# Where eight conditioning steps run in a two-layer decoder step: in the first mixer's heads, or later in the routing and in the gate arithmetic

## The chip, the cores and the metric

The kernel runs on one core of a Trainium2 chip. Its time is the device time of one execution in microseconds; where several runs are given, their median. The engines are named TensorE (PE in the profile), VectorE (DVE), ScalarE (ACT), GpSimd (POOL) and SyncE (SP); the last two mostly start transfers here. TensorE's clock has two levels, 1.2 and 2.4 GHz, and the profile gives the granted clock as a share of the higher one.

## The reference

One inference step of a decoder with two layers, for a prompt of 512 tokens and 8 samples of 8 tokens (576 tokens in all), width 1024, all in float32. Each layer has a mixer and a mixture of experts; both are conditioned by shifts, scales and gates that come from a vector c, one for the prompt and one for each sample:

```python
cmod = jax.nn.silu(c)
for l in range(DEPTH):
    mod = cmod @ p['w_ada'][l] + p['b_ada'][l]
    sh1, sc1, g1, sh2, sc2, g2 = [u[:, None, :] for u in jnp.split(mod, 6, axis=-1)]
    h = rmsnorm(x, p['norm_g'][l, 0]) * (1 + sc1) + sh1
    ...
    x = x + g1 * mix
    h = rmsnorm(x, p['norm_g'][l, 1]) * (1 + sc2) + sh2
    x = x + g2 * hier_moe(h, p['moe_wrg'][l], p['moe_brg'][l], p['moe_wre'][l], p['moe_bre'][l],
                          p['moe_w1'][l], p['moe_w3'][l], p['moe_w2'][l])
```

The mixer of layer 0 is a gated linear recurrence with 8 heads (queries, forget gates, values and output gates are projections of h; a chunked scan; a norm over each head; an output projection). The mixer of layer 1 is an mLSTM with 4 heads of 512, whose gates come from a convolved projection. The experts: 16 of them, two for each token, chosen by a group and then within the group.

`w_ada` holds 1024 x 6144 numbers for each layer. The product with cmod is what the document calls the conditioning. It is needed in pieces: the first third of a layer's columns holds sh1 and sc1, the second g1 and sh2, the last sc2 and g2.

## The kernel before, in words

Activations are kept transposed: 128 features on the partitions, 576 tokens along the free dimension, so a layer's input is eight tiles of 128 x 576. All weights but a few come through a ring of eight slots of 128 x 1024 (512 KB). SyncE walks a fixed list of sources (`ring_sources`, line 105) and loads entry n as soon as entry n - 8 has been used; TensorE raises the semaphore `slot_used` after the last matmul on a slot. The order of the list and TensorE's own program, written out by hand, are what sets the order of the work. Each engine runs its instructions in order and waits on counting semaphores.

The conditioning of a layer is cut into three groups of 2048 columns, so there are six groups, 0 to 5. A step (`ada_step`, line 597) takes four ring slots, one for each 512 columns of a group, each holding 256 of the 1024 input rows, and does eight matmuls into the four quarters of one PSUM bank (line 604; the profile counts two records for each). Four steps make a group. In group 0, ahead of everything else, the four steps sum in PSUM. The other five groups are done by 20 steps that each close their sum; VectorE copies the first step's bank into a row buffer `modrow` (line 1733) and adds the other three (line 1736). Later four transposes (line 623) turn a row buffer, and `modulation` on VectorE (line 1601) adds the bias and writes the shifts, scales and gates.

Sixteen of the 20 steps are spread over the eight heads of the first mixer, two to each; the last four ("tail") run around the last head's scan. In the program of TensorE the heads overlap by one. While VectorE and ScalarE work on head h (`elementwise`, `exponentials`), TensorE does for head h + 1 the projections of gates, queries and output gate (`project`, line 582), the first step, then for head h the raw scores (lines 713 to 720), for head h + 1 the values (`values`, line 696), the second step, and for head h the scan (lines 728 to 758) and the head's norm (line 594). The bank pairs 0 (banks 0 and 1) and 1 (banks 2 and 3) are shared by the projections and the steps and are handed back by `pair_free`; the first step of a head writes bank 2, the second bank 0. On VectorE the second step's addition stands in `scan` ahead of the product Vx (line 1759) and of the causal mask (line 1762).

After the heads come the output projection with the residual (`gated`), then the routing of the first experts (`moe(0)`): the sums of squares for the norm (line 651), the eight normed tiles and the logits (line 831), transposes of the tokens (line 841), which ScalarE copies out and GpSimd stores to memory (`h_rows`), the choice of experts on VectorE, ranks (lines 856 to 867), slot lists (lines 879, 880), and a gather of each expert's token rows (GpSimd, line 447). Then 16 experts, each with six ring slots (lines 905 and 911). The second layer begins with a projection and convolution over 16 tiles; its gates are summed over the tiles and then worked out on four partitions of VectorE and ScalarE (lines 2112 to 2146, 1484 to 1490) while TensorE makes the first head's queries and keys (`queries_and_keys`) and turns the gate rows (lines 1081, 1085). The states of the samples come in by SyncE, the first of them read at line 1151.

Of the kernel before, what the change touches and what calls it, by code (L numbers as in the profile page):

```python
# [26 lines left out]
ALU = mybir.AluOpType  # L27
# [3 lines left out]
P = 128  # L31
# [33 lines left out]
ADA_STEPS = 20  # L65
N_ADA0, N_HGS = 16, 12 * H + 4 * (ADA_STEPS - 2 * H)
# [37 lines left out]

def ring_sources():
# [6 lines left out]
    step = iter(range(ADA_STEPS))  # L112

    def next_step():
        t = next(step)
        return ada_sources(1 + t // 4, t % 4)

    for h in range(H):
        out += [SLOTS["hg"] + 4 * h + q for q in range(3)] + next_step()
        out += [SLOTS["hg"] + 4 * h + 3] + next_step()  # L120
    at["tail"] = len(out)
    for _ in range(ADA_STEPS - 2 * H):
        out += next_step()
    for name, n in (("wo", N_WO), ("moe0", 0), ("xm", N_XM), ("z", N_Z), ("md", N_MD), ("moe1", 0)):
        at[name] = len(out)
        out += range(SLOTS[name], SLOTS[name] + n) if n else moe_sources(int(name[-1]))
    assert sorted(out) == list(range(NSLOT))
    return at, out
# [7 lines left out]
for _name, _n in (("ada", 2), ("hg", 6 * H), ("tail", ADA_STEPS - 2 * H), ("wo", DC), ("moe0", 0),  # L136
# [62 lines left out]
def build(nc, io):  # L199
    with ExitStack() as ctx:  # L200
# [28 lines left out]
        def carve(spec, start=0):  # L229
# [34 lines left out]
            ("slot_value", 2, 2 * TJ), ("wpart", 3 * TJ), ("wrest", 2 * TJ)])  # L264
# [31 lines left out]
        for name, *dims in (("P0", 512), ("P1", 384), ("P2", 256), ("P3", 128), ("Ps", 64), ("kb", 512),  # L296
# [25 lines left out]
            "ho_ready rs_h hsum_ready alone_ready raw_ready vr_full").split()  # L322
# [244 lines left out]
        def _(pe):  # L567
# [30 lines left out]
            def ada_step(rs, turns, p, si, first, final):  # L598

                for kk in range(2):  # L600
                    for j in range(4):
                        if kk == 0:
                            pe.wait_ge(slot_full[rs[j]], 16 * (turns[j] + 1))
                        mm = pe.matmul(ps[32 * j:32 * (j + 1), 2 * p, :], silc_wide[2 * si + kk],  # L604
# [5 lines left out]
            def ada_first(steps):  # L610

                for si in steps:
                    ns = [RING["ada"] + 4 * si + j for j in range(4)]
                    ada_step([n % R for n in ns], [n // R for n in ns], 0, si, si == 0, si == 3)

            def ada_head(at, freed, p, si):

                pe.wait_ge(pair_free[p].sem, freed)
                ada_step(*at, p, si, True, True)

            def turn_ada_rows(group, bank):
                for m in range(4):
                    mm = pe.transpose(ps[:, bank, P * m:P * (m + 1)], modrow[:, group, P * m:P * (m + 1)], ident)
                s["turned"].on(mm)

# [44 lines left out]
            def slot_of(u, i, k):  # L670

                n = RING["hg"] + 12 * u + k
                return n % R, 3 * i + n // R

            def project(u, i, norm=None):

                for q in range(3):
                    r, turn = slot_of(u, i, q)
                    feature_tile("hg", turn, [r], q % 2, 6 * i + (uh + 3 * u + q // 2), h_rhs, DC,
                                 norm if q == 0 else None)  # L680

            def mod_step(u, i, b):

                at = list(zip(*(slot_of(u, i, (3, 8)[b] + j) for j in range(4))))
                ada_head(at, 6 * i + (uh + 3 * u + b + 1), 1 - b, 2 * u + b)
# [14 lines left out]
            def tail_step(t):  # L700

                ns = [RING["tail"] + 4 * t + j for j in range(4)]
                ada_head(([n % R for n in ns], [n // R for n in ns]), USES["tail"] // 2 + t // 2, 1 - t % 2, t)
# [63 lines left out]
            mod_step(0, 0, 0)  # L767
            values(0, 0)
            mod_step(0, 0, 1)
            per = {used: 24, s["raw_scores"]: 2, s["scores_turned"]: 2, s["scored"]: 2, s["scored_s"]: 2, s["upd"]: 2, s["upd_s"]: 2, s["o_full"]: 4,  # L770
                   s["head_ss"]: 2}
# [10 lines left out]
            mod_step(1, last, 0)  # L782
            scores(0, last)
            values(1, last)
            mod_step(1, last, 1)
# [35 lines left out]

            def moe(layer):
# [1599 lines left out]
```

## Time and profile before

| what | value |
|---|---|
| median of 3 runs | 1926.96 us (1925.49 to 1933.54) |
| the profiled execution's own time | 1926.25 us |
| its span | 1923.4 us, mean granted clock 0.939 |
| TensorE busy | 1720.5 us, 89% |
| VectorE busy | 779.0 us, 40% |
| ScalarE busy | 372.5 us, 19% |
| GpSimd busy | 192.1 us, 10% |
| moved by transfers | 336.49 MB, mean 175 GB/s |
| line 604, all 24 conditioning steps | 384 records |

The first number is what the change is measured by. The span is the part of the execution that the profile sees, from the first to the last instruction. The busy share of TensorE is modelled, so that its waits say more than the share: a wait is idle time in front of an instruction, with what ended it. In the prediction's order the heads lie from 42 to 470 us, the output projection ends at 534, the routing at 571, the experts at 758, and the gate arithmetic of the second layer lies around 956 to 997.

### The profile page before, as it was taken

How to read it: one execution, taken by the hardware profiler on the slowest of the kernel's cores; microseconds unless marked ns; L12 is line 12 of the kernel's file. 1: busy time of each engine (PE TensorE's matmuls, PEld its weight loads, DVE VectorE, ACT ScalarE, POOL GpSimd, SP SyncE). 2: the span in 40 equal slices, each digit the busy share in tenths (PEclk: the TensorE clock that was granted, in tenths of full speed). 3: DMA queues.
4: the chain of work that ended last, by engine and by line, in shares of the span. 5: the costliest groups of instructions: out<-in, count | busy, mean ns of one | idle time of the engine just before them, and what ended most of it. 6: DMA issues, size and time to landing. Idle time of an engine off the chain costs nothing.

```text
span 1923.4 us, 24287 instructions
## 1 busy us (share of the span) xinstructions
PE 1720.5 (89%) x9648; PEld 1255.8 (65%) x9648; DVE 779.0 (40%) x1690; ACT 372.5 (19%) x614; POOL 192.1 (10%) x294
## 2 busy tenths in 40 slices
PE   5999999997969997799979999999998997889983
PEld 2777777774748886677753654645636775778863
DVE  1234344445252110666665654555554114221104
ACT  3212222222031111311121121311311002111111
POOL 0000000000011222000003003021040000122110
PEclk9999899998979999899979998999999998899996
DMA  8444444444238998411117319155082122679923
GB/s 347 156 154 145 143 154 154 154 155 187 75 115 282 381 364 312 168 56 55 50 54 266 146 44 343 34 180 225 22 321 91 66 68 91 206 263 370 365 88 148
DMA packets 95843, 336.49 MB, mean 175 GB/s; under 512 B 15824, under 2 KB 15824, under 8 KB 94976
## 3 DMA queue, kind: packets, MB, share of 16 engines
q1 hardware_dynamic: 63648, 234.13, 34.2%
q0 software_dynamic: 32096, 100.96, 14.2%
q8 instruction: 71, 1.16, 0.3%
q14 instruction: 28, 0.23, 0.0%
HBM read 281.78 MB, written 70.03 MB: 183 GB/s over the span
## 4 chain that ended last, share of the span: by engine, by line
PE 78%; DVE 9%; DMA 6%; ACT 3%; issue 2%; POOL 1%; DVEq 0%; SPq 0%; POOLq 0%; ACTq 0%
PE ps L582 30%; PE ps L905 13%; PE ps L911 6%; PE ps L696 4%; PE ps L594 3%; PE ps L1205 2%; PE ps L1126 2%; PE ps L604 2%; PE ps L917 2%; DMA out_mc_s<-ring 2%; DMA ring<-in_c 2%; PE ps L1178 2%; PE ps L1161 1%; PE ps L1151 1%; DMA arena<-y_rows 1%
## 5 line engine op out<-in xcount | busy, mean ns | idle before, releaser
L582 PE MATMUL ps<-hT,ring 128*128 128x288 f32 x1792 | 464.5, 420 | 15.2 <-ACT hT L1277 9.9
L582 PEld LDWEIGHTS ps<-hT,ring 128*128 128x128 f32 x1792 | 350.7, 197 | 121.6 <-issue 13.8
L905 PEld LDWEIGHTS ps<-arena,ring 128*128 128x128 f32 x2048 | 240.1, 196 | 21.0 <-issue 14.4
L905 PE MATMUL ps<-arena,ring 128*128 128x128 f32 x2048 | 241.3, 280 | 6.6 <-DVE arena L1900 5.3
L582 PE MATMUL ps<-arena,ring 128*128 128x288 f32 x768 | 188.4, 409 | 3.4 <-DVE arena L2298 3.4
L582 PEld LDWEIGHTS ps<-arena,ring 128*128 128x128 f32 x768 | 146.8, 191 | 44.6 <-DVE arena L2298 3.9
L1907 DVE TENSOR_TENSOR arena<-ps,arena 128x128 f32<-128x128 f32 x64 | 18.6, 291 | 283.6 <-ACT arena L1396 283.6
L911 PE MATMUL ps<-ring,arena 128*128 128x512 f32 x256 | 114.8, 592 | 0.0
L911 PEld LDWEIGHTS ps<-ring,arena 128*128 128x128 f32 x256 | 46.3, 190 | 46.9 <-issue 46.9
L696 PE MATMUL ps<-ring,hT 128*128 128x128 f32 (+1 forms) x640 | 73.7, 275 | 1.0 <-DVE arena L1733 1.0
L696 PEld LDWEIGHTS ps<-ring,hT 128*128 128x128 f32 (+1 forms) x640 | 71.7, 181 | 2.9 <-DVE arena L1733 1.9
L604 PE MATMUL ps<-ring,cols 128*32 128x512 f32 x384 | 58.1, 644 | 17.1 <-DMA ring<-in_wstream 16.9
L1655 DVE SCALAR_TENSOR_TENSOR xT<-ps,modt,xT 128x288 f32<-128x288 f32 x16 | 8.3, 517 | 151.0 <-PE ps L582 151.0
L543 POOL DMA_DIRECT2D out_mc_s<-arena x64 | 34.6, 541 | 320.1 <-DVE arena L2244 313.1
L1736 DVE TENSOR_TENSOR arena<-arena,ps 128x512 f32 (+1 forms) x15 | 10.3, 687 | 131.6 <-PE ps L604 131.5
L453 POOL DMA_INDIRECT y_rows<-arena,idx x32 | 31.8, 995 | 313.6 <-ACT arena L1388 313.6
L1396 ACT ACTIVATE arena<-ps 128x128 f32<-128x128 f32 x64 | 17.7, 277 | 227.3 <-PE ps L905 227.3
L1388 ACT ACTIVATE arena<-ps,arena 128x1024 f32<-128x1024 f32 x32 | 35.6, 1114 | 123.9 <-PE ps L911 123.9
L1178 PE MATMUL ps<-arena 128*128 128x512 f32 x128 | 59.2, 605 | 0.0
L2244 DVE SCALAR_TENSOR_TENSOR ring<-ring,xT,ps 128x512 f32<-128x512 f32 x64 | 43.5, 742 | 24.4 <-PE ps L1161 24.4
L1263 ACT ACTIVATE hT<-xT 128x576 f32<-128x576 f32 x24 | 15.6, 678 | 190.3 <-DVE xT L1659 185.7
L2084 DVE SCALAR_TENSOR_TENSOR arena<-arena,cols 128x512 f32<-128x512 f32 x96 | 45.5, 516 | 6.5 <-DVE arena L2082 2.1
(420 smaller groups left out, 2166.5 us busy)
## 6 DMA issues: line engine op xcount, KB each, us to landing
ring<-in_wstream SPq DMA_DIRECT2D x376, 512.0 KB, 5.7
ring<-in_c SPq DMA_DIRECT2D x32, 512.0 KB, 6.7
arena<-in_c SPq DMA_DIRECT2D x32, 512.0 KB, 7.2
out_mc_s<-arena POOLq DMA_DIRECT2D x64, 256.0 KB, 5.8
out_mc_s<-ring POOLq DMA_DIRECT2D x64, 256.0 KB, 6.4
arena<-in_wstream POOLq DMA_DIRECT2D x24, 512.0 KB, 9.5
arena<-y_rows POOLq DMA_DIRECT2D x8, 1024.0 KB, 8.3
arena<-in_hg POOLq DMA_DIRECT2D x8, 512.0 KB, 4.1
```

The costliest lines, as they stand in the source:

```text
L582: mm = pe.matmul(ps[:, 2 * p + half, 0:TH], ring[:, r, c * P:(c + 1) * P], rhs(k)[:, TH * half:TH * (half + 1)], start=(k == 0), stop=(k = ...
L594: mm = pe.matmul(ps[:, banks[half], 0:TH], lhs[k], rhs[k][:, TH * half:TH * (half + 1)], start=(k == 0), stop=(k == n - 1))
L604: mm = pe.matmul(ps[32 * j:32 * (j + 1), 2 * p, :], silc_wide[2 * si + kk], ring[:, rs[j], kk * 512:(kk + 1) * 512], start=(first and kk = ...
L696: mm = pe.matmul(dst, hT[:, c, P * j:P * j + m], ring[:, r, c * P:(c + 1) * P], start=(c == 0), stop=(c == DC - 1))
L905: mm = pe.matmul(ps[:, n // 2, P * (n % 2):P * (n % 2 + 1)], w[:, P * c:P * (c + 1)], rows[:, c, :], start=(c == 0), stop=(c == DC - 1))
L911: mm = pe.matmul(ps[:, bank + half, :], hid[:, f, :], w[:, 512 * half:512 * (half + 1)], start=(f == 0), stop=(f == FT - 1))
L917: mm = pe.transpose(ps[:, 2 + c // 4, P * (c % 4):P * (c % 4 + 1)], rows[:, P * c:P * (c + 1)], ident)
L1126: mm = pe.matmul(ps[0:m, bank, 0:hi - P * j], ml["kz"][:, i, P * j:P * j + m], ml["q"][:, i, P * j:hi], start=(i == 0), stop=(i == HT - 1))
L1178: mm = pe.matmul(of_cp, ml["ktok"][:, j, P * k:P * (k + 1)], ml["vtok"][:, j, MD * h:MD * (h + 1)], start=(j == 0), stop=(j == 3))
L1205: mm = pe.matmul(ps[:, 2 * p, P * j:TP], lhs, weighted[j], start=(j == 0), stop=(j == 3), skip_group_check=True)
L2084: ins = stt(dst, src, w, dst, ALU.mult, ALU.add)
L2244: s["c_done"].on(stt(C[:, k, :], C[:, k, :], mx["wcb"][:, TS * b + TS - 1:TS * (b + 1)], ps[:, 4 + k, :], ALU.mult, ALU.add))
```

## The change

Eight of the sixteen steps leave the heads. A head keeps one step, which now takes two 512-column tiles of the first layer's groups 1 and 2 and two quarters of their input rows; VectorE adds the two halves after the turn (`head_modulation`). Group 3, the first third of the second layer, takes the tail's four steps. Group 4 runs in four steps within the first routing: ahead of the sums of squares, behind them, behind the transposes of the tokens, and behind the slot lists. Group 5 runs in the gate arithmetic: two steps ahead of the first queries and keys, two behind them. In both late groups the four steps sum in one PSUM bank (5 and 6), ScalarE copies the bank once, four transposes turn it, and VectorE adds the bias. The ring's list has the sixteen slots of group 4 between the output projection and the first experts, and those of group 5 between the second layer's first projection and its z slots. Some PSUM banks of the routing are renumbered (4 for the slot lists, 7 for the ranks, 2 in place of 4 for the transposed tokens).

```diff
     for h in range(H):
-        out += [SLOTS["hg"] + 4 * h + q for q in range(3)] + next_step()
-        out += [SLOTS["hg"] + 4 * h + 3] + next_step()
-    at["tail"] = len(out)
-    for _ in range(ADA_STEPS - 2 * H):
-        out += next_step()
-    for name, n in (("wo", N_WO), ("moe0", 0), ("xm", N_XM), ("z", N_Z), ("md", N_MD), ("moe1", 0)):
+        out += [SLOTS["hg"] + 4 * h + q for q in range(3)] + head_sources(h)
+        out += [SLOTS["hg"] + 4 * h + 3]
+    for name, n in (("tail", 3), ("wo", N_WO), ("late4", 4), ("moe0", 0), ("xm", N_XM), ("late5", 5), ("z", N_Z), ("md", N_MD), ("moe1", 0)):
...
+            def summed_step(phase, bank, si):
+
+                ns = [RING[phase] + 4 * si + j for j in range(4)]
+                ada_step([n % R for n in ns], [n // R for n in ns], bank, [si] * 4, si == 0, si == LATE_STEPS - 1)
...
                     project(1 - u, i + u)
-                    mod_step(1 - u, i + u, 0)
+                    mod_step(1 - u, i + u)
                     scores(u, i)
                     values(1 - u, i + u)
-                    mod_step(1 - u, i + u, 1)
                     scan(u, i)
...
+                late_step(layer, 0)
                 sums_of_added(nr)
+                late_step(layer, 1)
...
+                late_step(layer, 2)
+
+                rank, total = ps[:, 7, 0:TJ * NE], ps[:, 6, 0:NE]
...
+                s["inv_full"].on(by_slot(rows=ps[:, 4, 128:128 + 2 * NE], ready=2 * layer))
+                late_step(layer, 3)
+                if layer == 0:
+                    pe.wait_ge(s["late_rows"].sem, 1)
+                    turn_rows_of(mo["late"], 0)
...
             gate_sums()
+            summed_step("late5", 6, 0)
+            summed_step("late5", 6, 1)
...
             queries_and_keys(0)
+            summed_step("late5", 6, 2)
+            summed_step("late5", 6, 3)
+            pe.wait_ge(s["late_rows"].sem, 2)
+            turn_rows_of(mx["P0"], 7)
...
                 act.activation(mo["r1"], mo["r1"], ACT.Exp)
                 s["top_out"].on(act.activation(mo["s2"], mo["s2"], ACT.Exp))
+                if layer == 0:
+                    act.wait_ge(used, RING["late4"] + 4 * LATE_STEPS)
+                    s["late_rows"].on(act.copy(mo["late"], ps[:, 5, :]))
                 silu_set()
...
             act.wait_ge(x_kept, 16)
+            act.wait_ge(used, RING["late5"] + 4 * LATE_STEPS)
+            s["late_rows"].on(act.copy(mx["P0"], ps[:, 6, :]))
...
                 s["at_ready"].on(dve.tensor_copy(hg["ktw"][0:64, 4, :], ps[0:64, 5, P:2 * P]))
-                if ahead:
-                    head_rows(*ahead, 1)
                 dve.wait_ge(pair_free[1].sem, 3 * h + (uh + 3))
...
                 s["xw_ready"].on(ins)
+                if layer == 0:
+                    modulation(4, 0, 7)
...
             V.link(dve, tt(sum4, sum4, ident[:, 3 * BLK:4 * BLK], ALU.add))
+            modulation(5, 7, 8)
+            s["mod_read"].on(dve.tensor_copy(own4[0:BLK, :], own[0:BLK, 0:4]))
```

On TensorE, in the loop over the heads, from the scores of head h to the sample updates of its scan; first the kernel before (696 is the value projection of the next head, 604 the second step, 728 to 739 the scan).

```order
L720 MATMUL ps<-cols,arena 64x128
L690 REGISTER_ALU
L696 MATMUL ps<-ring,hT 128x128 x32
L696 MATMUL ps<-ring,hT 64x128 x8
L604 MATMUL ps<-ring,cols 32x512 x8
L728 MATMUL ps<-cols,arena 128x128 x4
L730 ISA
L731 ISA
L733 MATMUL ps<-arena 128x128 x4
L736 REGISTER_ALU
L739 MATMUL ps<-arena 128x512 x2
```

The same place in the changed kernel, whose lines are up to three further down (698 is the value projection, 731 to 742 the scan).

```order
L723 MATMUL ps<-cols,arena 64x128
L692 REGISTER_ALU
L698 MATMUL ps<-ring,hT 128x128 x32
L698 MATMUL ps<-ring,hT 64x128 x8
L731 MATMUL ps<-cols,arena 128x128 x4
L733 ISA
L734 ISA
L736 MATMUL ps<-arena 128x128 x4
L739 REGISTER_ALU
L742 MATMUL ps<-arena 128x512 x2
```

The second step is gone from between the value projection and the scan; nothing else moved there.

On TensorE in the routing of the changed kernel, from the last transposes of the conditioning rows (621) to the ranks (865); 603 is a late step, 652 the sums of squares, 838 the logits, 848 the transposes of the tokens.

```order
L621 MATMUL ps<-cols,arena 128x128 x4
L603 MATMUL ps<-ring,cols 32x512 x8
L652 MATMUL ps<-hT,cols 128x288 x4
L603 MATMUL ps<-ring,cols 32x512 x8
L838 MATMUL ps<-hT,cols 32x288 x16
L848 MATMUL ps<-cols,hT 128x128 x8
L855 MATMUL ps<-arena 128x20 x4
L855 MATMUL ps<-arena 64x20
L848 MATMUL ps<-cols,hT 128x128 x24
L848 MATMUL ps<-cols,hT 64x128 x8
L603 MATMUL ps<-ring,cols 32x512 x8
L865 MATMUL ps<-arena 128x64
```

Three of the four late steps are seen; the three rows of line 603 are new there, and the fourth stands behind the slot lists, ahead of the four transposes of the late rows and of the first expert.

On TensorE in the gate arithmetic of the changed kernel, from the gate sums (1046, 1047) to the turned gate rows (1100, 1104); 593 is the first head's queries and keys, 621 the transposes of the late rows.

```order
L1046 MATMUL ps<-arena 64x288
L1047 MATMUL ps<-arena 64x288
L603 MATMUL ps<-ring,cols 32x512 x16
L593 MATMUL ps<-arena 128x288 x16
L603 MATMUL ps<-ring,cols 32x512 x16
L621 MATMUL ps<-cols,xT 128x128 x4
L1100 MATMUL ps<-cols,arena 128x4 x4
L1100 MATMUL ps<-cols,arena 64x4
```

Before, the gate sums (1033, 1034) were followed at once by the queries and keys (594), and these by the turned gate rows (1081); the two rows of line 603 and the row of line 621 are new.

## Rows read from the trace of the kernel before

**Rows 1.** Page, the chain that ended last: shares of the span by engine

```profile
PE 78%; DVE 9%; DMA 6%; ACT 3%; issue 2%; POOL 1%; DVEq 0%; SPq 0%; POOLq 0%; ACTq 0%
```

**Rows 2.** Timeline, a head's second step and scan: start, us, engine, line, [idle <-releaser]

```profile
169.80 1.92 PE L604 MATMUL ps<-ring,cols 128*32 128x512 f32 x16
...
170.39 0.26 ACT L1321 COPY arena<-ps 64x128 f32<-64x128 f32 x1
...
171.66 0.66 PE L728 MATMUL ps<-cols,arena 128*128 128x128 f32 x4
...
172.57 1.21 DVE L1759 TENSOR_TENSOR arena<-arena,cols 64x1024 f32<-64x1024 f32 x1
173.71 0.68 DVE L1762 TENSOR_TENSOR arena<-ps,cols 128x512 f32<-128x512 f32 x1
...
174.44 1.13 PE L739 MATMUL ps<-arena 32*128 32x512 f32 x4 [1.23 <-DVE arena L1762]
```

**Rows 3.** Timeline of TensorE, the projection behind the first head's second step

```profile
82.57 23.54 PE L582 MATMUL ps<-hT,ring 128*128 128x288 f32 x96 [0.98 <-DVE arena L1736]
```

**Rows 4.** Timeline, the routing

```profile
536.54 1.24 PE L651 MATMUL ps<-hT,cols 128*128 128x288 f32 x4 [0.73 <-ACT hT L1263]
...
538.58 0.68 ACT L1272 ACTIVATE arena<-arena 128x576 f32<-128x576 f32 x1
...
540.83 0.69 DVE L1623 TENSOR_TENSOR hT<-xT,arena 128x512 f32<-128x512 f32 x1
...
544.44 5.80 PE L831 MATMUL ps<-hT,cols 128*32 128x288 f32 x32 [6.67 <-ACT hT L1277]
...
554.49 1.98 PE L841 MATMUL ps<-cols,hT 128*128 128x128 f32 x16 [0.23 <-ACT arena L1373]
...
558.84 0.32 DVE L1862 TENSOR_TENSOR arena<-arena,ps 128x160 f32<-128x160 f32 x1
```

**Rows 5.** Waits of TensorE from 565 to 760 us: total us, times, longest

```profile
PE ps L917 <- DMA arena<-h_rows,idx: 5.8, 1, 5.8
```

**Rows 6.** The chain that ended last, first experts: start, us, what, count

```profile
562.92 4.47 DMA arena<-h_rows,idx
...
570.71 9.57 PE ps L905 x64
...
595.35 7.14 PE ps L905 x64
...
606.80 7.14 PE ps L905 x64
```

**Rows 7.** DMA issues of the whole span: count, median us from issue to landing

```profile
arena<-h_rows,idx POOLq DMA_INDIRECT x32, 7.9
```

**Rows 8.** Timeline, the gate arithmetic and the first sample

```profile
967.50 1.17 PE L1034 MATMUL ps<-arena 128*64 128x288 f32 x2
...
972.39 10.87 PE L594 MATMUL ps<-arena 128*128 128x288 f32 x32 [3.72 <-DVE arena L2049]
...
974.71 0.64 ACT L1475 COPY arena<-ps 128x576 f32<-128x576 f32 x1 [8.77 <-PE ps L594]
...
986.48 1.15 ACT L1477 ACTIVATE arena<-ps 128x576 f32<-128x576 f32 x2
...
987.34 0.72 PE L1081 MATMUL ps<-cols,arena 4*128 4x4 f32 x10 [4.08 <-DVE arena L2146]
...
991.33 5.63 PE L1110 MATMUL ps<-arena 128*128 128x128 f32 x32
...
1019.76 1.06 PE L1151 MATMUL ps<-arena 128*32 128x512 f32 x8
```

**Rows 9.** Busy time by stretch (PE, PEld, DVE, ACT, POOL), granted clock, DMA share, GB/s

```profile
570.00:573.00 3.00, 2.29 (x10) 2.29 (x11) 0.66 (x1) 0.00 (x0) 0.98 (x1) 0.50 0.70 216
600.00:700.00 100.00, 100.00 (x694) 82.69 (x693) 22.20 (x54) 14.73 (x26) 20.29 (x23) 1.00 0.98 368
990.00:993.00 3.00, 3.00 (x26) 2.46 (x26) 0.00 (x0) 0.00 (x0) 0.00 (x0) 0.50 0.77 249
```

More of the change, by code:

```diff
@@ L102, in ada_sources, with head_sources @@
     return [SLOTS[f"ada{group // 3}"] + 4 * (4 * (group % 3) + j) + si for j in range(4)]
+def head_sources(h):
+    return [SLOTS["ada0"] + 4 * (4 + 2 * (h // 2) + g // 2) + 2 * (h % 2) + g % 2 for g in range(4)]
 def ring_sources():
@@ L111, in ring_sources @@
     at["hg"] = len(out)
[L112 to L116, printed above, removed]
     for h in range(H):
-        out += [SLOTS["hg"] + 4 * h + q for q in range(3)] + next_step()
-        out += [SLOTS["hg"] + 4 * h + 3] + next_step()
-    at["tail"] = len(out)
-    for _ in range(ADA_STEPS - 2 * H):
-        out += next_step()
-    for name, n in (("wo", N_WO), ("moe0", 0), ("xm", N_XM), ("z", N_Z), ("md", N_MD), ("moe1", 0)):
-        at[name] = len(out)
-        out += range(SLOTS[name], SLOTS[name] + n) if n else moe_sources(int(name[-1]))
+        out += [SLOTS["hg"] + 4 * h + q for q in range(3)] + head_sources(h)
+        out += [SLOTS["hg"] + 4 * h + 3]
+    for name, n in (("tail", 3), ("wo", N_WO), ("late4", 4), ("moe0", 0), ("xm", N_XM), ("late5", 5), ("z", N_Z), ("md", N_MD), ("moe1", 0)):
+        at[name] = len(out)
+        if name in ("tail", "late4", "late5"):
+            for si in range(LATE_STEPS):
+                out += ada_sources(n, si)
+        else:
+            out += range(SLOTS[name], SLOTS[name] + n) if n else moe_sources(int(name[-1]))
     assert sorted(out) == list(range(NSLOT))
@@ L596, in wide, with ada_step @@
                 return mm
-            def ada_step(rs, turns, p, si, first, final):
+            def ada_step(rs, turns, bank, si, first, final):
                 for kk in range(2):
@@ L612, in ada_first, with turn_rows_of, turn_ada_rows @@
                 for si in steps:
[L613 to L621, printed above, removed]
+                    summed_step("ada", 0, si)
+            def summed_step(phase, bank, si):
+                ns = [RING[phase] + 4 * si + j for j in range(4)]
+                ada_step([n % R for n in ns], [n // R for n in ns], bank, [si] * 4, si == 0, si == LATE_STEPS - 1)
+            def turn_rows_of(rows, bank):
                 for m in range(4):
-                    mm = pe.transpose(ps[:, bank, P * m:P * (m + 1)], modrow[:, group, P * m:P * (m + 1)], ident)
+                    mm = pe.transpose(ps[:, bank, P * m:P * (m + 1)], rows[:, P * m:P * (m + 1)], ident)
                 s["turned"].on(mm)
+            def turn_ada_rows(n, bank):
+                turn_rows_of(modrow[:, n, :], bank)
             def block_sums(n, j):
@@ L700, in tail_step @@
             def tail_step(t):
[L702 to L703 removed]
+                ns, p = [RING["tail"] + 4 * t + j for j in range(4)], 1 - t % 2
+                pe.wait_ge(pair_free[p].sem, USES["tail"] // 2 + t // 2)
+                ada_step([n % R for n in ns], [n // R for n in ns], 2 * p, [t] * 4, True, True)
             def scores(u, pair):
@@ L851, in moe @@
                     turn_h(j)
-                rank, total = ps[:, 2, 0:TJ * NE], ps[:, 6, 0:NE]
+                late_step(layer, 2)
+                rank, total = ps[:, 7, 0:TJ * NE], ps[:, 6, 0:NE]
                 both = shaped(both_b, TJ, NE)
@@ L1597, in by_seq, with modulation @@
                 return ap.rearrange("p (b t) -> p b t", b=NB)
-            def modulation(group, bank):
+            def modulation(group, bank, turned):
                 layer, third = group // 3, group % 3
-                dve.wait_ge(s["turned"].sem, group + 1)
+                dve.wait_ge(s["turned"].sem, turned)
                 turned = ps[:, bank, :].rearrange("p (m j r) -> p m j r", m=4, j=4)[:, :, :, 0:NV]
@@ L1611, in modulation, with head_modulation @@
                     V.link(dve, stt(amod[:, layer, k], modt[:, layer, 24 * k + 8:24 * k + 16, :], 1.0, g, ALU.add, ALU.mult))
+            def head_modulation(i, bank):
+                dve.wait_ge(s["turned"].sem, i + 2)
+                turned = ps[:, bank, :].rearrange("p (m j a r) -> p m j a r", m=4, j=2, a=2)
+                of = slice(16 + 8 * i, 24 + 8 * i)
+                bias = col("bada", LAYERS, 48)[:, 0, of].rearrange("p (j m) -> p m j", m=4)
+                rows = modt[:, 0, of, :].rearrange("p (j m) r -> p m j r", m=4)
+                V.link(dve, tt(rows, turned[:, :, :, 0, 0:NV], bias.unsqueeze(3).broadcast_to([P, 4, 2, NV]), ALU.add))
+                V.link(dve, tt(rows, rows, turned[:, :, :, 1, 0:NV], ALU.add))
+                if i == 2:
+                    g = col("ng", LAYERS, 2, DC)[:, 0, 1, :].unsqueeze(2).broadcast_to([P, DC, NV])
+                    V.link(dve, stt(amod[:, 0, 1], modt[:, 0, of, :], 1.0, g, ALU.add, ALU.mult))
             def norm(n):
```

100 lines of the change are left out of this document (54 added, 46 removed).

## The prediction

> **What bounds the kernel now.** I read the chain that ended last first: TensorE carries 78% of it [rows 1], so a TensorE instruction that is taken off a busy stretch and put where TensorE waits anyway is worth its own length, and one that is moved from a wait to a wait is worth nothing. Then I went through the three stretches that the change touches in order of time, all engines together: one head, the routing, the gate arithmetic. Last I read TensorE's waits, the transfers and the granted clock in the stretches where steps arrive.
>
> In the heads the reader is to see that the second conditioning step of a head (line 604, sixteen records, 1.92 us) begins where the value projection ends, at 169.80, and that everything behind it is pushed back: the transposes to 171.66, VectorE's Vx (line 1759), which stands behind VectorE's own addition of the step's rows, to 172.57, the mask (line 1762) to 173.71, and TensorE's sample updates (line 739) to 174.44 after a wait of 1.23 us for that mask [rows 2]. In the routing TensorE waits 0.73, then 6.67 us [rows 4], and 5.8 us for the first gather [rows 5]. In the gate arithmetic it is idle from 968.67 to 972.39 and from 983.26 to 987.34 [rows 8].
>
> **The change part by part.** The total of matmuls and of loaded bytes stays; 8 of 24 steps change place, and their rows are summed in PSUM, so that eight additions on VectorE become two copies on ScalarE.
>
> *Heads, seven times.* Without the second step the transposes start at about 169.8. Vx needs the copied values, which ScalarE has done at 170.65 (170.39 + 0.26) [rows 2]; in place of 172.57 it can start at 170.72, 1.85 earlier, and with it the mask and line 739. From there the head runs as before, and the step stands between two links of the chain from head to head, so the next head starts 1.85 earlier too: 7 x 1.85 = 13.0. Bounds: at the least the old wait of 1.2 closes up, 7 x 1.2 = 8.6; if VectorE's addition (0.6 us and more in front of Vx) came off as well, 7 x 2.6 = 18. I take 1.85, the value that the rows give directly.
>
> *First head.* Ahead of the loop the second step stands alone before the next projection, which moreover waited 0.98 us for VectorE to read its bank [rows 3]. That bank is no longer written: 1.92 + 0.98 = 2.9. Together the heads give **-15.9** (between -11.5 and -21).
>
> *Routing, step 1 of 4* stands before the sums over the added squares. TensorE waits 0.73 before their second half, so they end 1.9 - 0.7 = 1.2 later. Their reader ScalarE has the scale ready at 539.26 (538.58 + 0.68), but VectorE comes to use it only at 540.83 [rows 4]: 1.6 of cover, so 0; without that cover 1.2. *Step 2* lies in the wait of 6.67 us before line 831: 0. *Step 3* starts when the last rows are turned (554.49 + 1.98 = 556.5) and ends at 558.4; the rank matmuls behind it are asked for by VectorE at 558.84 [rows 4], half a microsecond later: I take +0.25, between 0 and 1.9 (the whole step). *Step 4*, the copy on ScalarE and four transposes (1.9, or 3.8 at half clock, + 0.6 + 0.7) lie under the 5.8 us in which TensorE waits for the gather [rows 5]: 0.
>
> *The ring in the routing.* Sixteen half-megabyte loads now stand ahead of the first expert's. Before, eight expert slots lay ready when the routing ended; now four are requested when step 3 releases its slots (558) and four after step 4 (563). The first four fall on the last stores of the token rows, and the gather waits for those stores. The gather took 4.47 us from issue to landing with nothing beside it [rows 6]; the median of the 32 gathers, most of them beside a full ring, is 7.9 [rows 7]. So +0 to +3.4 for the gather, and I estimate as much as 2 more for the store ahead of it; I take +2.25. Here a rule speaks against the change: the Trainium skill, DMA: Bandwidth & Descriptors, "Issuing engines are not separate DMA queues", says that transfers started by different engines run on the same 16 engines and interleave, so that GpSimd's queue is no refuge from SyncE's loads; by it the gather goes to 7.9 us and the sum becomes 1.2 us worse. The routing in all: **+2.5** (0 to +6).
>
> *Gate arithmetic, steps 1 and 2* start at 968.67, where the gate sums end (967.50 + 1.17), and stand before the query and key tiles, which began at 972.39, so 3.7 us are free and the two need 3.8 at full clock, 7.6 at half. TensorE is at half there: a tile takes 2.3 us until ScalarE reads it at 974.71 [rows 8]. If it stays at half, ScalarE's first read, behind which the softplus of the gates queues, is 3.9 late; if the two steps bring it to full, the first tile is 1 us shorter and nothing is late. I take +0.5. *Steps 3 and 4* fill 983.26 to 987.3. Their eight loads, 4.2 MB, are requested from about 970.5; at the 368 GB/s of the expert stage [rows 9] they are there at 984 (an estimate), in time. But ScalarE's copy of their rows queues behind the last two key tiles, which end at 987.63 (986.48 + 1.15); copy 0.6, transposes 0.7: 988.95, and the transposes of the gate rows (line 1081), which began at 987.34, stand behind them [rows 8]: +1.6. Against it: after 990 TensorE ran at half level, 1.2 of 2.4 GHz [rows 9], and line 1110 took 5.63 us; with less idle time ahead I take 1.2 of the 2.8 us that full clock would give. The gates in all: **+0.9** (-1.5 to +5). The z slots and four states are now requested from 986 on, 6 MB, 17 us at the same rate, so until about 1004; the first state is read at 1019.76 [rows 8]: 0, and nothing until that cover of 16 us is gone.
>
> *The rest.* The reading of the turned rows takes four more additions on VectorE after the last head, while TensorE is at the first output tile: 0. A head loads eight slots in place of twelve: 0, since the waits in these rows are for VectorE and none is for the ring [rows 2, 3].
>
> **The sum.** -15.9 + 2.5 + 0.9 = -12.5 on the profiled execution's own time, 1926.25 us (span 1923.4 and 2.85 around it): **1913.8 us**. That execution lies 0.7 below the median of the runs, 1926.96; the three runs differ by 8 us, so I allow some 3 us for what differs from run to run.
>
> **The rivals.**
> *What fills the gaps is waited for* (25%). The late steps run at half clock and the transfers meet: routing +6, gates +5 in place of +3.4, 1913.8 + 7.6 = 1921.4, which a measurement can't tell from no change. For it: both stretches had TensorE at half level [rows 9]. Against: the idle stretches are as long as the steps.
>
> *The steps keep the clock up* (9%). The first expert took 9.57 us at half level where later ones take 7.14 [rows 6], and line 1110 the 2.8 above: -2.4 and another -1.6, 1909.8. Against it: TensorE still has several microseconds without work before both. The Trainium skill, TensorE: Matmul & The Clock Gate, "Part 1: The HAM clock gate", would have it so: the throttled state is the default and activity releases it, so work put into idle stretches pays twice.
>
> *The expert stage loses its lead* (5%), the one that ends slower than before. From the fourth expert on, twelve experts move nine half-megabyte transfers each (six ring slots, gather, scatter, a load for the overflow), 4.72 MB; an expert takes TensorE 11.45 us (606.80 - 595.35) [rows 6], which asks 412 GB/s of a stage that moved 368 at a share of 0.98 [rows 9]. If 368 is the limit, each lacks 12.8 - 11.45 = 1.35 us, 12 x 1.35 = 16.2, which a ring eight slots ahead has absorbed till now: 1913.8 + 16.2 = 1930.0, and above 1936.6 if the gates go badly too. It decides if TensorE reaches the first expert before its four slots have landed. Against it: the only transfer that TensorE waits for in the whole stage is the first gather [rows 5].
>
> **How the numbers follow.** My forecast 61%, the rivals 25, 9 and 5%. A difference under 0.5%, 9.6 us here, can't be told from no change: below 1917.3 is faster, above 1936.6 slower. Forecast and clock rival are faster, 0.70; the first rival same, and the third mostly so, 0.26; slower 0.04. The range takes the upper bound of the heads with the best of the gates on one side, and the first rival on the other: 1906 to 1921.5, which leaves out the third rival and the far ends, less than 2 in 10.
>
> **What would show it.** In the changed profile a head has one group of sixteen records of the step, line 739's counterpart starts some 2.8 us after the value projection ends (4.6 before), and the eight heads are 15 to 16 us shorter from the first projection to the output projection. Routing, from the last output tile to the first expert's matmuls, is 1 to 5 us longer, with the gather landing later; in the gates the transposes of the gate rows come about 2 us later against the gate sums. It is wrong if the heads give under 11 us, if TensorE waits for the ring in the expert stage, or if one of the two late places costs over 6.

## The result, and the profile after

The changed kernel takes 1900.48 us (median of 4 runs, 1897.72 to 1904.93), the kernel before 1926.28 in the same job: a ratio of 0.9872, 95% interval 0.9841 to 0.9902. Timed again beside later experiments it took 1899.81 (6 runs). It is 25.8 us faster where 12.5 was forecast, and lies below the range of 1906 to 1921.5.

| place, profiled execution | before | after | difference |
|---|---|---|---|
| output projection begins | 472.15 | 438.18 | -33.97 |
| first residual of the last output tile on VectorE | 534.51 | 502.22 | -32.29 |
| first expert's matmuls | 570.71 | 542.74 | -27.97 |
| gate sums end | 968.67 | 941.34 | -27.33 |
| first sample of the second mixer | 1019.76 | 994.95 | -24.81 |
| span | 1923.4 | 1903.1 | -20.3 |

In these two profiles the heads give 34 us in place of 15.9, and the routing takes 4.3 back. The profiled execution of the changed kernel is the slowest of its four runs; the 4.5 us that it loses behind the first sample are in code that the change doesn't touch. Both kernels were profiled a second time (below), and a stretch differs by some us between two profiles of one kernel: from the first sample to the end it took 903.6 and 901.8 us before, 908.1 and 904.5 after, and the output projection began at 472.15 and 474.08 before, 438.18 and 442.33 after. So the heads give 30 to 36 us, by which two profiles are compared.

One head of the changed kernel, timeline of all engines (start, us, engine, line; the idle time before and what ended it in brackets), the place of [rows 2]:

```profile
148.50 1.92 PE L603 MATMUL ps<-ring,cols 128*32 128x512 f32 x16
...
152.21 9.20 PE L698 MATMUL ps<-ring,hT 128*128 128x128 f32 x80
...
152.66 0.27 DVE L1801 COPY arena<-ps 64x128 f32<-64x128 f32 x1
152.86 1.21 DVE L1803 TENSOR_TENSOR arena<-arena,cols 64x1024 f32<-64x1024 f32 x1
161.34 0.66 PE L731 MATMUL ps<-cols,arena 128*128 128x128 f32 x4
...
161.93 0.26 ACT L1341 COPY arena<-ps 64x128 f32<-64x128 f32 x1
162.04 0.69 DVE L1806 TENSOR_TENSOR arena<-ps,cols 128x512 f32<-128x512 f32 x1 [7.97 <-PE ps L731]
...
162.82 1.13 PE L742 MATMUL ps<-arena 32*128 32x512 f32 x4
...
168.51 1.88 PE L593 MATMUL ps<-arena,cols 128*128 128x288 f32 x4 [0.75 <-ACT arena L1360]
```

Read VectorE's second row, Vx (line 1803). It starts at 152.86, while TensorE still computes the value projection, and 9 us before ScalarE copies that projection's values (161.93). So it doesn't read them: they are the next head's, and Vx reads this head's own, copied one head earlier. When the transposes are done, only the mask (line 1806) is left, and line 742 starts 1.41 us after the values end (162.82 - 161.41), without a wait; before, 4.57 (174.44 - 169.87).

The routing of the changed kernel, the chain that ended last (start, us, what, count), the place of [rows 6]:

```profile
512.17 5.80 PE ps L838 x32
...
525.55 5.21 DMA h_rows<-arena
...
531.63 7.72 DMA arena<-h_rows,idx
...
542.74 9.83 PE ps L918 x64
```

The last store of the token rows has come onto the chain, and the gather takes 7.72 us in place of 4.47. The gate arithmetic, the same view:

```profile
941.34 4.93 PE ps L603 x32
...
947.87 10.95 DMA ring<-in_wstream
...
958.87 1.92 PE ps L603 x10
...
960.87 0.59 ACT xT L1522
...
961.50 0.66 PE ps L621 x4
962.16 0.65 PE ps L1100 x10
```

The last late step waits for the ring until 958.87; then come ScalarE's copy and the turn of the late rows, and the turn of the gate rows (line 1100; TensorE's timeline has it at 962.09) begins 20.75 us after the gate sums end, where it was 18.67 (987.34 - 968.67).

### The profile page after: what moved, and what is told of

Its sections match the earlier page's. It is cut to its first block, busy times and chain, and to the rows that moved or that the text cites. A ratio compares the mean times of both kernels' runs of the same rounds, so it can differ in the third digit from the quotient of the medians.

```text
span 1903.1 us, 24299 instructions
## 1 busy us (share of the span) xinstructions
PE 1717.9 (90%) x9656; PEld 1250.7 (66%) x9656; DVE 776.6 (41%) x1689; ACT 373.2 (20%) x616; POOL 192.1 (10%) x294
## 3 DMA queue, kind: packets, MB, share of 16 engines
q0 software_dynamic: 32096, 100.96, 14.3%
## 4 chain that ended last, share of the span: by engine, by line
PE 77%; DVE 9%; DMA 7%; ACT 3%; issue 2%; POOL 0%; SPq 0%; DVEq 0%; POOLq 0%; ACTq 0%
PE ps L581 29%; PE ps L918 13%; PE ps L924 6%; PE ps L698 4%; PE ps L593 3%; PE ps L1225 2%; PE ps L1146 2%; PE ps L930 2%; DMA out_mc_s<-ring 2%; PE ps L603 2%; PE ps L1198 2%; DMA ring<-in_c 1%; DMA ring<-in_wstream 1%; PE ps L1181 1%; PE ps L1171 1%
## 5 line engine op out<-in xcount | busy, mean ns | idle before, releaser
L1952 DVE TENSOR_TENSOR arena<-ps,arena 128x128 f32<-128x128 f32 x64 | 18.7, 292 | 283.7 <-ACT arena L1421 283.7
L1945 DVE COPY arena<-ps 128x1024 f32<-128x1024 f32 x32 | 39.2, 1225 | 22.3 <-PE ps L930 22.3
L930 PE MATMUL ps<-cols,arena 128*128 128x128 f32 x272 | 37.2, 282 | 12.2 <-DMA arena<-h_rows,idx 12.2
```

The costliest lines, as they stand in the source:

```text
L930: mm = pe.transpose(ps[:, 2 + c // 4, P * (c % 4):P * (c % 4 + 1)], rows[:, P * c:P * (c + 1)], ident)
L1945: s["hsT_ready"].on(dve.tensor_copy(mo["hsT"][:, e % 2].rearrange("p c n -> p (c n)"), ps[:, 2:4, :].rearrange("p a n -> p (a n)")))
```

## The experiments

The theory was that the heads' term was too small because Vx left the path altogether, and that falls of TensorE's clock to its lower level in the heads went with it. The rival was that only the step's length counts and the rest is chance.

**Vx late and Vx first.** Two one-place moves on VectorE, in opposite directions. In the changed kernel Vx goes back behind the wait for the transposes:

```diff
+                dve.wait_ge(s["scores_turned"].sem, h + 1)
                 s["vx_ready"].on(tt(hg["Vx"][0:64], v[0:64, 4, :].unsqueeze(1).broadcast_to([64, NB, P]),
                                     own[0:64, :].unsqueeze(2).broadcast_to([64, NB, P]), ALU.mult))
-                dve.wait_ge(s["scores_turned"].sem, h + 1)
```

> The changed kernel with one line of VectorE moved back: the product Vx (line 1803) stands behind the wait for the transposes again, ahead of the mask; no step returns to the heads. Theory 1 (the heads' term was too small because Vx reads values that were there since the head before, so that without the step's addition it leaves the path): TensorE waits 1.1 us for the mask ahead of line 742 in every head (Vx 1.21 and mask 0.69 behind the transposes, where now the mask alone stands), 8 x 1.1 = 9, and where the clock falls behind that wait, as it did behind 3 of 6 such waits in the kernel before, the scan from line 742 to line 593 takes 7.3 or more in place of 5.7: up to 3 x 1.6 = 5 more. 1909 to 1914. Rival (only the length of the step on TensorE counts, and the rest of the gain is the clock by chance): within 2 us of 1900.5.

In the kernel before, Vx goes ahead of the addition of the second step's rows, and nothing else moves:

```diff
-                if ahead:
-                    head_rows(*ahead, 1)
                 dve.wait_ge(pair_free[1].sem, 3 * h + (uh + 3))
                 s["vx_ready"].on(tt(hg["Vx"][0:64], v[0:64, 4, :].unsqueeze(1).broadcast_to([64, NB, P]),
                                     own[0:64, :].unsqueeze(2).broadcast_to([64, NB, P]), ALU.mult))
+                if ahead:
+                    head_rows(*ahead, 1)
```

> The kernel before with one move on VectorE: Vx (line 1759) stands ahead of the addition of the second step's rows (line 1736); both steps stay in the heads. Theory 1: the mask ends 1.14 us earlier, the wait of 1.23 us ahead of line 739 all but closes, 7 x 1.14 = 8, and with the wait the falls of the clock in the scan go as well, up to 5 more: 1913 to 1918.5. Rival (the step's length alone): the addition still stands ahead of the mask, so nothing comes of it, 1924 to 1928. Against the changed kernel it also says what is left of the step itself: 7 x 1.9 + 2.9 = 16 for the heads.

Vx late: 1910.74 us (1901.51 to 1914.7, 5 runs), ratio to before 0.9921 (0.9893 to 0.9949). Vx first: 1908.27 (1906.02 to 1912.33, 4 runs), against 1926.99 for the kernel before in the same job, ratio 0.9897 (0.9866 to 0.9927). With these two every combination of step and late Vx has been run. From the first score matmul of a head to its sample updates (lines 713 to 739, now 716 to 742), the same in every head measured to 0.1:

| us | Vx behind the transposes | Vx early |
|---|---|---|
| step in the head | 15.74 (before) | 14.60 (Vx first) |
| no step in the head | 13.73 (Vx late) | 12.58 (after) |

The step is worth 2.01 to 2.02 us and Vx 1.14 to 1.15, and they add to 3.16. So the rival falls: the place of one VectorE instruction gives 18.7 us of median without any step being moved (14 to 26 by the interval), where I allowed 13 at most. The trace of Vx first shows less: its output projection begins at 459.80, 12.4 us earlier than in the first profile of the kernel before and 14.3 earlier than in the second. Order gives 7 x 1.14 = 8.0 of that.

Vx late, timeline of the same place, is how the wait comes back:

```profile
164.00 1.22 DVE L1804 TENSOR_TENSOR arena<-arena,cols 64x1024 f32<-64x1024 f32 x1 [9.18 <-PE ps L731]
165.14 0.68 DVE L1806 TENSOR_TENSOR arena<-ps,cols 128x512 f32<-128x512 f32 x1
...
165.87 1.13 PE L742 MATMUL ps<-arena 32*128 32x512 f32 x4 [1.09 <-DVE arena L1806]
```

**Does the wait bring the clock down?** Both kernels with a wait there were profiled once more, with no edit.

> The kernel before, profiled once more. Theory 1 (the gain in the heads has two parts: 3.16 us a head of order, the same in every head, and falls of the clock that come and go): line 713 to line 739 is 15.74 in each of the seven heads again, while the scan from line 739 to line 594 is 5.7 in some heads and 7.3 to 8.4 in others, not necessarily the first three. Rival (the falls are fixed by the program's place): the same three heads, 7.3, 7.3 and 8.4.

> The changed kernel with Vx behind the wait for the transposes, profiled once more. Theory 1: the wait of 1.08 us ahead of line 742 stands in each of the seven heads, and behind some of them the scan takes 7.3 in place of 5.7, as in the kernel before. Rival (a wait of about a microsecond there brings no fall by itself): 5.7 in all of them again.

The kernel before, again, timeline of TensorE in a head, with the windows of the same two stretches behind it (length, busy PE, PEld, DVE, ACT, POOL with counts, granted clock, DMA share, GB/s):

```profile
124.20 1.13 PE L739 MATMUL ps<-arena 32*128 32x512 f32 x4 [1.22 <-DVE arena L1762]
...
127.51 3.42 PE L755 MATMUL ps<-arena 128*128 128x8 f32 x16
130.86 0.69 PE L758 MATMUL ps<-arena 64*128 64x64 f32 x2
132.30 2.29 PE L594 MATMUL ps<-arena,cols 128*128 128x288 f32 x4 [0.75 <-ACT arena L1340]
```

```profile
120.00:126.00 6.00, 4.78 (x38) 2.66 (x31) 4.04 (x8) 1.71 (x3) 0.00 (x0) 1.00 0.78 269
127.00:132.00 5.00, 4.55 (x22) 4.34 (x20) 2.12 (x4) 0.60 (x1) 1.09 (x2) 0.50 0.64 251
```

From 127 on the scan runs at half level, and line 739 to line 594 takes 8.10 us. In the kernel before it took 7.31, 7.32, 8.40, 5.69, 5.69, 5.69 in the six heads of the loop, and in the second profile 8.10, 5.68, 5.69, 8.52, 5.69, 8.35: other heads, so no fixed place. With Vx late it was between 5.68 and 5.70 in all twelve, each behind a wait of 1.08 or 1.09, so in these two executions a wait of that length alone didn't do it. With Vx first, and in every profile of the changed kernel and of its variants, it was 5.7 in all six heads of the loop (the last head, which runs behind the tail steps, took 7.17 once with Vx first). In the profiles the falls thus went whichever half of the change was made: 6 of 12 scans with step and wait together, 0 of 12 with the wait alone, 0 of 6 with the step alone. That is two, two and one executions, and the two of Vx late, 1901.51 and 1901.87 us at a mean granted clock of 0.947, are shorter than its four others, 1908.07 to 1914.7 at 0.939 to 0.943, which left no trace. Whether scans fell in those isn't known, so it isn't shown that the wait alone never brings a fall. For the changed kernel and its variants with the same heads it is firmer: 0 of 54 scans in nine profiles. What makes the clock fall stays open.

**No late steps.** The four steps and sixteen loads of the routing are left out, and in another kernel those of the gate arithmetic:

```diff
                 if layer == 0:
-                    summed_step("late4", 5, si)
...
-                    act.wait_ge(used, RING["late4"] + 4 * LATE_STEPS)
-                    s["late_rows"].on(act.copy(mo["late"], ps[:, 5, :]))
+                    s["late_rows"].on(act.activation(mo["late"], cols[:, 0:512], ACT.Identity, scale=0.0))
```

> The changed kernel without the four steps of the routing and their sixteen loads: the turned rows of group 4 are zeros, so that the second layer's first gate and second shift are the bias alone; its second routing and whatever follows 1500 us are not to be compared. Theory 1 (contention of the ring's loads): from the end of the output projection to the first expert's matmuls 36.2 us as before, in place of 40.5, with the gather at 4.5 us, issued when VectorE has its list. Rival (the routing is longer for another reason, as the bank numbers or the order of the transposes): 38 us or more without any step.

> The changed kernel without the four steps of the gate arithmetic and their sixteen loads: the turned rows of group 5 are zeros, so that the second layer's second scale and gate are the bias alone. Theory 1 (the copy and the turn of the late rows stand behind ScalarE's last key tile and the ring's last landing): the turned gate rows come 18.7 to 19.5 us after the gate sums end, in place of 20.8, and the first sample (line 1171) at 51 to 52 in place of 53.7. Rival (the rest of the gates is longer by the clock, whatever the steps do): the first sample still at 53 or more.

Without the routing's steps, the first expert's matmuls start 36.15 us after the output projection's last tile (541.46 - 505.31), as before (36.20); with them 40.52. The gather is issued at 533.76, behind VectorE's list, and takes 4.30:

```profile
532.62 0.20 DVE idx L1917
...
533.76 4.30 DMA arena<-h_rows,idx
```

So the new bank numbers cost nothing, and the steps and their loads cost what is between 36.2 and 40.52. But that is the longest of six: where the late steps stand as in the changed kernel, the stretch took 40.52, 39.43 (second profile), 39.05 and 38.85 (the two of Vx late), 40.51 (without the gates' steps) and 39.14 (gate rows first, below), and the gather 6.04 to 7.72. Without these steps in the routing it was 36.04 to 36.20 in four profiles. The cost is 2.7 to 4.3 us. The gather in the first profile of Vx late, its chain:

```profile
540.24 6.25 DMA arena<-h_rows,idx
```

In the gates theory 1 fell: without any step the turn of the gate rows begins 20.60 us after the gate sums, no earlier than with them (20.75, and 20.13 in the second profile). The first sample comes 56.6 us after the gate sums, later than with the steps, and the one execution took 1900.42 us, as the changed kernel does. Timeline of that kernel:

```profile
958.27 1.15 ACT L1497 ACTIVATE arena<-ps 128x576 f32<-128x576 f32 x2
...
959.33 0.61 ACT L1516 ACTIVATE xT<-cols 128x512 f32<-128x512 f32 x1
...
959.99 1.12 PE L620 MATMUL ps<-cols,xT 128*128 128x128 f32 x4 [5.05 <-ACT xT L1516]
...
961.04 1.12 PE L1095 MATMUL ps<-cols,arena 4*128 4x4 f32 x10
```

The copy stands behind ScalarE's last key tile, and the turn behind the copy: that queue alone makes the 2 us, and the ring's landing ends at nearly the same time. With the steps the granted clock is also higher, 0.91 between 941 and 966 against 0.70 without them, where TensorE waits; the tile behind takes 4.79 us (line 1130) against 6.17 (windows of the two, with the steps first):

```profile
941.00:966.00 25.00, 22.32 (x146) 10.46 (x146) 17.22 (x49) 7.56 (x13) 0.55 (x1) 0.91 0.76 285
```

```profile
941.00:966.00 25.00, 15.70 (x84) 11.32 (x85) 16.73 (x48) 7.62 (x13) 0.55 (x1) 0.70 0.09 27
```

**Late steps at other places.** First one place earlier each, the third and fourth:

```diff
                 late_step(layer, 1)
+                late_step(layer, 2)
...
-                late_step(layer, 2)
+                late_step(layer, 3)
...
-                late_step(layer, 3)
```

> The changed kernel with the third and the fourth late step of the routing one place earlier: the third stands right behind the second, ahead of the logits, the fourth where the third stood; the same loads and matmuls. Theory 1 (the routing costs 5 us because the ring's loads for the experts, released by the last two steps, fall on the stores of the token rows and on the first gather): the first four expert slots land before the stores, the other four still fall on the last store and the gather: 1 to 3 us faster, 1897.5 to 1899.5, the first gather at 5 to 7 us in place of 7.7. Rival (the late steps cost by standing on TensorE's path): the third step fills idle time either way and the fourth gains a place ahead of the ranks, so the time is 1900.5 within 1, and the gather stays at 7.7.

Then all of them, the first into a wait ahead of the output projection:

```diff
+            summed_step("early", 4, 0)
...
-                late_step(layer, 0)
+                late_step(layer, 1)
                 sums_of_added(nr)
-                late_step(layer, 1)
+                late_step(layer, 2)
+                late_step(layer, 3)
...
-                late_step(layer, 2)
...
-                late_step(layer, 3)
```

> The changed kernel with the four late steps of the routing each one or more places earlier: the first in the wait for the last head's output ahead of the output projection (2.5 us idle there), the second ahead of the sums of squares, the third and fourth ahead of the logits; no step is left behind the logits, and some banks change number. The same loads and matmuls. Theory 1 (contention of the loads with the stores and the first gather): all eight expert slots land before the stores, the gather is issued when VectorE has its list, 1.9 us earlier, and takes 4.5 us in place of 7.7: 5 us faster, 1895.5, between 1894 and 1897; if the fourth step waits for its loads ahead of the logits it gives up to 1 of it back. Rival (the cost lies in the steps' time on TensorE): four steps still take 7.7 us of TensorE between the same ends, so 1900.5 within 1.5, with the gather still late.

They took 1895.58 (1893.54 to 1901.09) and 1896.97 us (1892.22 to 1903.28). From the last output tile to the first expert it is 38.86 and 36.15 us. The former is within what the steps took in their old places (38.85 to 40.52), so its trace shows no gain. The latter is the kernel before's own length, and 35.81 and 35.86 when it was run again below. Three of the four steps still stand in this stretch, and the first, ahead of the output projection, delays nothing that the traces show: from the seventh head's sample updates to the output projection it is 44.9 and 47.0 us in its two profiles, 44.8 and 47.1 in those of the changed kernel. So the routing's cost is contention of transfers and not TensorE's time. Its chain:

```profile
507.13 7.01 DMA ring<-in_wstream
...
531.85 4.27 DMA arena<-h_rows,idx
...
539.51 9.56 PE ps L919 x64
```

The last step now waits for its loads, and the logits start 11.7 us after the output projection (515.07 - 503.36), 1.8 later than in the changed kernel. That costs nothing: they end 15.8 us after the output projection in both, since ScalarE makes the eight normed tiles in 5.36 us and the early logits take 5.80 us beside it. The gather, alone again, takes 4.27. In the first of the two the logits were late too, the first gather still took 5.15, and the store 6.11.

**The turn of the late rows behind the gate rows**, in the changed kernel, and with the edit above. VectorE's additions, and TensorE's wait for them (`mod_read`), move behind the gate rows with it:

```diff
-            pe.wait_ge(s["late_rows"].sem, 2)
-            turn_rows_of(mx["P0"], 7)
...
             s["turned_g"].on(mm)
+            pe.wait_ge(s["late_rows"].sem, 2)
+            turn_rows_of(mx["P0"], 7)
```

> The changed kernel as it is, timed beside the next three. All theories: 1900.5 within 2; the heads' periods from line 716 to line 716 45.4 to 47.5, the scan 5.7 in every head.

> The changed kernel with the turn of the late rows in the gate arithmetic (line 621) moved behind the turn of the gate rows (lines 1100, 1104), and VectorE's additions of their bias behind its copies of the turned gate rows. Theory 1 (the gates pay for a copy on ScalarE behind the last key tile and a turn that stand ahead of the gate rows, 2 us): the gate rows are turned 18.7 us after the gate sums end, in place of 20.2 to 20.8, and the late rows' turn fits the wait of 1.1 us behind them: 1 to 2 us faster, 1898.5 to 1899.5. Rival (the gate rows wait for ScalarE and VectorE anyway, or the late rows' turn and additions come onto the path behind): 1900.5 within 1, or up to 1 us slower.

> The kernel with the routing's late steps earlier (the first in the tail, the others ahead of the logits), timed beside the changed kernel in the same job. Theory 1 (4.3 us of contention in the routing taken out): 4 us faster than the changed kernel, 1896.5. Rival: within 1.5 of it.

> Both edits together: the routing's late steps earlier, the turn of the late rows behind the turned gate rows. Theory 1: the two gains add, 5 to 6 us faster than the changed kernel, 1894.5 to 1895.5. Rival: no faster than the first edit alone.

In one job: changed kernel 1899.81 (ratio to before 0.9867, interval 0.984 to 0.9895), gate rows first 1893.37 (0.9835, 0.9807 to 0.9862), first step in the tail 1893.59 (0.9831, 0.9803 to 0.9859), both 1893.09 (0.983, 0.9802 to 0.9858). The turn of the gate rows begins 19.41 us after the sums, not 18.7 as expected, since the ring's landing now holds the last step (chain of that kernel):

```profile
945.00 11.29 DMA ring<-in_wstream
...
956.33 1.90 PE ps L603 x10
958.24 0.65 PE ps L1097 x10
```

That is 0.7 us less than the changed kernel's 20.13 in the same job, so the trace accounts for 0.7 of the 6.4 us between the medians. The profiled executions are 3.9 us apart, and that lies ahead of the output projection, which begins at 438.37 against 442.33 in code that is the same; the first profile of the changed kernel had 438.18. So no gain of this edit beyond 0.7 us is shown. The routing edit was faster by median in both jobs, and in its job the trace has 3.6 us of the 6.2 in the routing (39.43 to 35.81); its interval still meets that of the changed kernel. The two don't add. All three beat both kernels by median, but only the routing edit has a reason that the traces show.

## Why the prediction missed

*The heads' step of 1.85 us each* failed; this is the step that made the forecast wrong. Its sentence was that Vx needs the values that ScalarE has copied at 170.65. They belong to the next head. Vx was late only because it stood behind VectorE's addition, which stood behind the step; with the addition gone it runs 9 us early. A head gives 3.16 us, 2.01 of it for the step and 1.15 for Vx, 7 x 1.31 = 9.2 more than forecast. The upper bound of 2.6 was too low for the same reason: it took the addition off, but left Vx on the path.

*The clock in the heads* wasn't in the sum at all. The period from head to head in the loop fell from 50.26 us (50.85 in the second profile) to 46.01, where order alone takes 3.16 of the 4.25: another 1.1 for each of six, mostly the falls in the scan, which before cost 1.6 to 2.8 us wherever they came. That the change took the falls away was not foreseen, and why it did isn't shown. [Rows 2] come from a head in which the scan had fallen, and I took its length as given.

The first head gave 3.05 (forecast 2.9), seven heads of order 22.1, the clock and what goes with it in the loop 6.5, and the stretch from the seventh head's updates to the output projection another 2.3: 34.0 in all. The 2.3 is no gain of the change: that stretch took 47.08 and 44.76 us in the two profiles of the kernel before, 44.77 and 47.09 in those of the changed one.

*The routing's +2.5* was too small but in its bounds: 4.3 in the profiles compared here, 2.7 to 4.3 over all. The logits start as late as before (9.95 and 9.93 us), as forecast; the gather is issued 1.0 us later against the output projection, because of the last store, and takes 3.25 longer, near the 7.9 of [rows 7] that I had as one end; over the six profiles it took 6.04 to 7.72. GpSimd's gather took 7.72 us beside SyncE's loads and 4.30 without them. The Trainium skill, DMA: Bandwidth & Descriptors, "Issuing engines are not separate DMA queues", would have it so, that transfers of different issuing engines interleave on the same 16 engines. I should have gone nearer to that end.

*The gates' +0.9* came out near: the gate rows 2.08 later (1.46 in the second profile) where +1.6 was forecast, by the queue on ScalarE that was named. The loads weren't in time: the last step began at 958.87, 17.5 us after the gate sums, where I had them landed 15 us after. The first tile behind took 4.79 in place of 5.63, a gain of 0.8 for the 1.2 that I took. From the gate sums to the first sample it is 53.6 us against 51.1, and in the second profiles 53.0 against 52.75: 0.3 to 2.5 more, where two profiles of one kernel differ by 1.7.

*The rivals.* Gaps that are waited for cost 2.7 to 4.3 in the routing and up to 2.5 in the gates, under the 6 and 5 written there, and a term of the heads of twice the size covered it. The clock is higher in the gates with the steps, as the windows show; before the first expert it isn't: that took 9.83 us, granted 0.50 in its first 5 us, against 9.57 and 0.54. The Trainium skill, TensorE: Matmul & The Clock Gate, "Part 1: The HAM clock gate", by which activity releases the throttle, would have had both; the trace agrees in the first. The experts' lead was never at risk: TensorE has no wait for the ring from the first expert to the end of that stage. None of the three signs that I gave for a wrong prediction came; the one that did was on the other side, line 742 at 1.4 us behind the values and not at 2.8.

## What to carry to other kernels

Ask of every instruction behind a removed one which version of its input it reads: where heads overlap, the same tile name can hold this head's or the next head's values, and an instruction can be late only by its place in its engine's queue. Such a place is cheap to change: here a move of one line, with no step moved, gave 18.7 us by median, 12 to 14 of them seen in the heads of its trace. Two profiles are one execution each; before a difference of a stage is explained, see what the same stage took in a second profile of the same kernel. Loads that a moved step releases count at the place where they land: put the step early enough that what it releases has landed before the next store and gather.

## What the runs showed that I had not expected

Falls of the clock in the scan may be an effect of two small things together. With the step and the wait, 6 of 12 scans of the loop fell; with either one left in, none of 18 did, in three executions. The medians fit this, but not only this: Vx first alone gives 18.7 us, the change without it (Vx late) 16.2, and both 25.8, less than the sum of the two; the intervals, 14 to 26 and 10 to 21, would allow much of that by chance. Also, the output projection, the same code in all these kernels, takes either 62.4 us, in ten profiles, or 64.0, in four: in the longer case it begins at half level (granted 0.57 in its first 4 us in each of the four, 1.00 in the first profile of the kernel before), so that two profiles of one kernel can differ by 1.7 us at a place that nothing touched.
